# First weight tiles of the MLP in all five raw places, the next layer's conditioning weights two tiles later, and the last group's low parts in pairs

**Trace summary.** How to read it: one execution, slowest core, us unless ns; L and a number is a source line. 1 busy time by engine, 2 the same in 40 slices (tenths; PEclk the granted TensorE clock), 3 DMA queues, 4 the chain that set the end, 5 groups by cost and what they waited for, 6 DMA issues and landing times.

```text
span 3294.2 us, 40452 instructions
## 1 busy us (share of the span) xinstructions
PE 3177.3 (96%) x15213; PEld 2594.2 (79%) x15213; DVE 1853.5 (56%) x2507; ACT 972.2 (30%) x1771; POOL 1541.3 (47%) x1727
## 2 busy tenths in 40 slices
PE   8999999998899999999999999999979999999998
PEld 6888887676787888888778888867758888888887
DVE  7533246887546665555565332478864545555555
ACT  2100114666222222222220001256661222222223
POOL 3433332323453556666744333323334556666665
PEclk7999999999899999999999999999999999999999
DMA  7333621000522222111243345200005121111112
GB/s 262 118 114 129 188 75 39 1 1 1 198 63 73 83 76 66 52 52 52 74 146 97 121 141 173 58 20 1 1 15 203 48 61 52 52 52 52 52 52 96
DMA packets 294440, 264.16 MB, mean 80 GB/s; under 512 B 10347, under 2 KB 274791, under 8 KB 293736
## 3 DMA queue, kind: packets, MB, share of 16 engines
q1 hardware_dynamic: 279410, 207.66, 21.2%
q10 hardware_dynamic: 14838, 53.94, 4.3%
HBM read 223.81 MB, written 30.41 MB: 77 GB/s over the span
## 4 chain that ended last, share of the span: by engine, by line
PE 88%; DVE 7%; issue 2%; ACT 2%; POOL 0%; ACTq 0%; DVEq 0%; POOLq 0%
PE lin L1186 57%; PE lin L1535 16%; PE aux L1426 2%; DVE pTL L2117 2%; PE pv L1442 2%; PE pv L1443 1%; DVE negm L2093 1%; PE lin L1402 1%; PE lin L1403 1%; PE pv L1291 1%; ACT pTH L1753 1%; PE lin L1368 1%; PE lin L1236 0%; PE lin L1237 0%; PE lin L1238 0%
## 5 line engine op out<-in xcount | busy, mean ns | idle before, releaser
L1157 POOL TENSOR_SCALAR unit<-wraw 128x512 fp32r<-128x512 f32 x396 | 322.5, 814 | 1015.0 <-PE lin L1186 694.6
L1186 PE MATMUL lin<-hH,unit 128*128 128x512 f32 x2272 | 718.1, 393 | 11.5 <-POOL wlo L1159 6.1
L1186 PE MATMUL lin<-hL,unit 128*128 128x512 f32 x2272 | 712.8, 390 | 0.0
L1186 PE MATMUL lin<-hH,wlo 128*128 128x512 f32 x2272 | 712.3, 390 | 0.0
L1159 POOL TENSOR_TENSOR wlo<-wraw,unit 128x512 fp32r<-128x512 f32 x396 | 564.5, 1425 | 33.0
L1186 PEld LDWEIGHTS lin<-hH,unit 128*128 128x128 f32 x2272 | 424.8, 189 | 100.2 <-issue 8.0
L1186 PEld LDWEIGHTS lin<-hH,wlo 128*128 128x128 f32 x2272 | 427.8, 188 | 90.2
L1186 PEld LDWEIGHTS lin<-hL,unit 128*128 128x128 f32 x2272 | 428.1, 188 | 89.8 <-issue 0.2
L1535 PE MATMUL lin<-fH,unit 128*128 128x512 f32 x1568 | 486.0, 390 | 0.6 <-DVE xT L2253 0.6
L2253 DVE SCALAR_TENSOR_TENSOR xT<-lin,adac,xT 128x512 f32<-128x512 f32 x448 | 328.6, 748 | 180.5 <-PE lin L1535 176.0
L1103 POOL TENSOR_SCALAR prob<-prob,fac 128x640 f32<-128x640 f32 (+7 forms) x256 | 182.5, 713 | 441.3 <-DVE fac L2087 423.4
(11 more groups left out here) (282 smaller groups left out, 4479.3 us busy)
## 6 DMA issues: line engine op xcount, KB each, us to landing
wraw<-in_w_ff SPq DMA_DIRECT2D x136, 512.0 KB, 4.0
wraw<-in_w_ada SPq DMA_DIRECT2D x80, 512.0 KB, 3.7
wraw<-in_w_in SPq DMA_DIRECT2D x78, 512.0 KB, 5.0
wraw<-in_w_o SPq DMA_DIRECT2D x24, 512.0 KB, 3.9
adar<-in_w_ada SPq DMA_DIRECT2D x16, 512.0 KB, 11.6
x_keep<-xT ACTq DMA_DIRECT2D x4, 2048.0 KB, 8.6
mix_keep<-tmp ACTq DMA_DIRECT2D x16, 512.0 KB, 3.1
gate_keep<-ropes ACTq DMA_DIRECT2D x16, 512.0 KB, 6.7
```

Of the source, the lines that this page charges most:

```text
L1157: pool.tensor_scalar(high, raw, 1.0, 1.0, ALU.mult, ALU.mult).then_inc(w_hi, 1)
L1186: mm = pe.matmul(lin[c % 2][:, hf], w, m(k, hf), start=first, stop=last)
```

**Starting point.**

- time, median of 3 runs: 3293.94 us (3293.86 to 3295.71)
- the profiled execution's own time: 3295.99 us
- its span in the profile: 3294.2 us
- TensorE (PE) busy: 3177.3 us, 96%
- VectorE (DVE), GpSimd (POOL), ScalarE (ACT) busy: 56%, 47%, 30%
- mean granted TensorE clock: 0.986
- chain that ended last: 88% PE, 7% DVE, 2% issue, 2% ACT
- high part of half a weight tile, POOL L1157: 814 ns mean
- low part of half a weight tile, POOL L1159: 1425 ns mean
- an eviction of a product into x, DVE L2253: 748 ns mean
- load of a `w_ff1` or `w_ff2` tile, issue to landing: 4.0 us median

**Task.**

```python
for l in range(DEPTH):                                   # DEPTH = 2
    cond = silu(c) @ w_ada[l] + b_ada[l]
    sh_a, sc_a, ga_a, sh_m, sc_m, ga_m = split(cond, 6)
    h = rmsnorm(x, g_mix[l]) * (1 + sc_a) + sh_a
    mixed = token_mixer(h)                               # conv and attention branches
    x = x + ga_a * (mixed @ w_o[l])
    h = rmsnorm(x, g_mlp[l]) * (1 + sc_m) + sh_m
    x = x + ga_m * (square(relu(h @ w_ff1[l])) @ w_ff2[l])   # 1024 -> 4096 -> 1024
return rmsnorm(x, g_final)
```

**Modification.** The first two tiles of `w_ff1` are planned like the tiles of `w_o` before them (any of five raw places, high parts in units 0 to 3). The scheme with three raw places and eight units begins at tile 2, with its unit count set to 6. The 16 tiles of `w_ada` stand behind `w_ff1` tiles 2 to 17 where they stood behind 0 to 15, and VectorE's and TensorE's parts of them move by two tiles; VectorE's call ahead of the first group goes. The four high and low parts of the last group's hidden layer, one behind each pair on ScalarE and on VectorE, are made two at a time: high parts behind pairs 1 and 2, low parts behind pairs 2 and 3.

```diff
--- before.py
+++ after.py
@@ -80,6 +80,7 @@
                   0: {1: (0, 1), 2: (1, 2), 3: (2, 3), 4: (3, 4), 5: (4, 6), 6: (6, 7), 7: (7, 8)}}
 
 
+ADA_FROM = 2
 PRODUCTS = 7
 EVICTED = 8
 QUADS = KC // 2
@@ -160,7 +161,7 @@
         def ff1(fg):
             for f in range(FG * fg, FG * fg + FG):
                 dense("w_ff1", 0, P * f, [("f1", f)])
-                for g, t in [x for x in [next(ahead, None)] if x]:
+                for g, t in [x for x in [next(ahead, None) if f >= ADA_FROM else None] if x]:
                     tiles.append(("ada", layer + 1, g, t))
 
         ff1(0)
@@ -189,8 +190,8 @@
     at, unit, ff, held, count, made = 0, 0, False, {}, [0] * RAW, {"split": 0, "ada": 0, "pair": 0}
     for n, t in enumerate(TILES):
         name = t[6][0] if t[0] == "split" else None
-        if name == ("f1", 0):
-            ff = True
+        if name == ("f1", ADA_FROM):
+            ff, unit = True, UNITS_W - 2
         if name and name[0] == "f2":
             ff = False
         while ff and at % RAW not in RAW_FF or name == ("ua", 0) and at % RAW != RAW - 2:
@@ -1506,9 +1507,9 @@
                             if fg >= 2:
                                 all_evicted(fg - 2, f % FG)
                             dense(("f1", f), H, L)
-                        if f < len(ahead):
-                            ada(ahead[f])
-                        elif f == len(ahead):
+                        if ADA_FROM <= f < ADA_FROM + len(ahead):
+                            ada(ahead[f - ADA_FROM])
+                        elif f == ADA_FROM + len(ahead):
                             ada(None)
                     if fg == 5 and layer + 1 < DEPTH:
                         pe.wait_ge(par_in, 16 * N_ROWS * (layer + 2))
@@ -1854,8 +1855,9 @@
                     for q in range(QUADS):
                         if q:
                             forms_high(fg, q)
-                        if fg == NFG - 2:
-                            last_high(q)
+                        if fg == NFG - 2 and q < 2:
+                            last_high(2 * q)
+                            last_high(2 * q + 1)
                 act.wait_ge(hid_lo, HID_LAYER * (layer + 1))
                 n2 = n0 + 2
                 if n2 == LAST:
@@ -2190,7 +2192,7 @@
 
                 def ff1(fg):
                     for f in range(FG * fg, FG * fg + FG):
-                        if layer + 1 < DEPTH and f < ADA_FIRST * ADA_TILES and f % FG:
+                        if layer + 1 < DEPTH and ADA_FROM <= f < ADA_FROM + ADA_FIRST * ADA_TILES and f % FG:
 
                             ada()
                         freed(dve, ("f1", f))
@@ -2254,12 +2256,9 @@
                                                  scalar=adac[:, 5 * KC + i:5 * KC + i + 1], in1=xT[:, i, half[h]],
                                                  op0=ALU.mult, op1=ALU.add).then_inc(x_made, 1)
 
-                if layer + 1 < DEPTH:
-
-                    ada()
                 ff1(0)
                 for fg in range(NFG - 1):
-                    if layer + 1 < DEPTH and FG * (fg + 1) < ADA_FIRST * ADA_TILES:
+                    if layer + 1 < DEPTH and FG * (fg + 1) < ADA_FROM + ADA_FIRST * ADA_TILES:
 
                         ada()
                     hid_forms(fg)
@@ -2272,8 +2271,9 @@
                         mod(dve, 0).then_inc(next_cols, 1)
                     for q in range(QUADS):
                         add_products(fg, q)
-                        if fg == NFG - 2:
-                            last_low(q)
+                        if fg == NFG - 2 and q in (1, 2):
+                            last_low(2 * q - 2)
+                            last_low(2 * q - 1)
                 for i in range(FULL[0]):
                     add_squares(dve, n2, i - 1, None)
                     residual(("f2", NFG - 1, i), 5 * KC, i, X_NO[n2, i, None])
```

**Predicted.** TensorE, busy 96% of the span, was taken to bound the kernel, so only its own waits count. The terms 9 + 0 + 1.9, near 10.5 to 11 us won, gave 3283.5 us, with a range of 3279 to 3288 us.

**Outcome.** The kernel now needs 0.5% less time.

The changed kernel takes 3277.85 us (median of four runs, 3276.84 to 3278.76), the kernel before 3293.9 us beside it: a ratio of 0.995 with a 95% interval of 0.9938 to 0.9963, 16.0 us less. The profiled spans differ by 17.2 us (3294.2 and 3277.0).

The account below looks back on a forecast made before the run.

Parts of the forecast that it names:

- terms of 9, 0 and 1.9 us: Gains forecast at the first layer's tile 2 (9 us), the MLP openings (0) and the layers' ends (1.9 us).
- the openings of the MLP: First layer's tile 0: 2.3 us go, but it opens like the second: 1.5 us won to 1.9 lost, counted 0.
- The late squares of the second layer: Second layer's MLP opening: TensorE stands 0.8 us for the squares and falls to clock 0.50, costing some 3.4 us.
- the largest part: First layer's tile 2: the 6.1 us wait goes, and 2.8 us of low clock behind it; together 9 us.
- the ends of the layers: Both layers' last group: 2 x 2.6 and 1.7 us go, 4.2 and 0.8 us come back; net 1.9 us won.

**Why the prediction was right in its direction and too small.**

The kernel was forecast at 3283.5 us, 10.5 us faster (its terms of 9, 0 and 1.9 us add to 10.9), and measured 3277.85 us, 16.0 us faster. The step that failed is the one on the openings of the MLP. It said that the first layer, once its first tile no longer waits, would open as the second layer already does, stand for the squares and lose the clock, so that the 2.3 us won there would come to nothing; and of the second layer's own opening it said nothing, as if it would stay as it was. Neither happened. The first layer kept its gain of 2.65 us, and the second layer's opening became 4.35 us shorter, 28.9 to 24.5 us from tile 0 to tile 2. These 7.0 us were counted as nothing; with them the forecast would have been 3276.5 us. Two kernels that differ only in the raw places and units of the first two tiles show it in the times as well: 3287.71 us with those of before and 3279.49 us with the new ones, 8.2 us (of which some 1.6 us are a low clock behind tile 0 that the kernel before did not have).

**What was wrong in it.** The late squares of the second layer were read as what an opening without a wait costs. They were the cost of GpSimd. There, before the change, the first tiles' high parts went into places that were already free, so GpSimd split three tiles without a stop just while VectorE made the low parts of the norm. A low part took 1.83 us, and two took 2.50 us, where two take 1.63 us when GpSimd stops in between. The last piece of the residual began 3.3 us after tile 0's first matmul, TensorE waited twice 0.4 us for sums of squares, and its clock fell to 0.50. The change puts the first two tiles into the places of the last two w_o tiles, so that GpSimd must wait for each of these: two pauses of about 0.7 us. With nothing but two such waits added to the kernel before, GpSimd paused in the same way, the second layer's opening took 24.5 us at a clock of 1.00, and the kernel took 3289.81 us beside 3294.66 us. That is the cause of the second layer's part, shown; its size is less certain, since the same opening without the pauses took 27.3 us in one kernel and 28.9 us in two others, as the clock stayed low for a shorter or a longer time. That the first layer kept its gain for the same reason is read from its trace alone (GpSimd pauses of 0.76 and 0.72 us, and no wait for the squares); it was not tried by itself.

VectorE's rows tell which operations GpSimd hinders. The low part (two operands in SBUF) stretched from 0.75 to 1.83 us; the instructions beside it that take one operand from PSUM stayed at 0.73 to 0.75 us all the time. Not every overlap costs VectorE: at 2598.25 us in the kernel before a low part took 0.81 us, while GpSimd's high part beside it took 1.06 us, where others took 0.62 us. The Trainium skill, page "SBUF — State Buffer", section "Who interferes with whom", has the rule: "A DVE instruction with two SBUF inputs contends with a GpSimd instruction that reads SBUF". By that rule, which these rows bear out, the squares' sum (two tiles in SBUF) had to stretch as well: it took 1.09 to 1.78 us beside GpSimd and 0.68 us where GpSimd stood still (in the first layer of the kernel before).

**What was right: the largest part.** The 6.1 us wait at the third weight tile came from a w_ada tile in its raw place, which VectorE used only after the norm, and 14 matmuls at the low clock behind it cost 2.8 us more. Forecast 9 us, found 9.2 us. Moving the w_ada tiles alone took 7.0 us off (3287.71 beside 3294.66 us), with the wait gone; a low clock of its own behind tile 0 took some 1.6 us back. So by the traces over half of the gain has this cause, and it needs the order of the tiles, not the two more raw places.

**What was right: the ends of the layers.** Forecast was a net of 1.9 us: the waits for the last low part and a low clock go, and VectorE, held by two low parts in a row, makes TensorE wait 1.0 us twice in each layer. Found were waits of 0.99 and 0.78 us in each layer, and a net of -0.5 us in the first layer and 2.3 us in the second, 1.8 us. The waits were foreseen; that the sum comes so near is in part luck, for whether the clock falls behind a stop varied from trace to trace. In the times the part is not clear of noise: the low parts in pairs alone gave 3293.57 us beside 3294.66 us, a ratio of 0.9999 (0.999 to 1.0008); the change without them gave 3279.49 us, where the whole change gave 3277.85 us.

The main cause of the measured outcome is thus the openings of the MLP: 9.2 us at tile 2 of the first layer, 2.65 us at its tile 0 and 4.35 us in the second layer are 16.2 of the traces' 17.2 us. The ends add 1.8 us; 0.6 us are lost ahead of the first MLP, where the change touches nothing, and 0.4 us in the rest of that MLP.

**What to carry to other kernels.**

When a stage of one layer is taken as the model for another, ask first why it runs as it does: the second layer's wait was no property of an opening without a wait, but of what GpSimd did beside it, and the same edit changed that too. Work that an off-path engine does early is not free if it slows the engine on the path, as GpSimd's splits slowed VectorE's low part from 0.75 to 1.83 us here; a wait that holds it back can shorten the kernel. Where another engine frees a transfer's place late, try first to move what that engine holds to a later place in the order: here that alone removed the 6.1 us wait, without more buffers.

**What the runs showed of the hardware that was not expected.**

Two added waits on GpSimd took 4.85 us off the kernel. And the same stop of TensorE did not always cost the clock. Behind a wait of 2.30 us for tile 0 the granted clock was 1.00 in the kernel before and 0.57 with the w_ada tiles moved alone; behind a wait of 2.6 us for the last low part, in the kernel before, it was 1.00 in the first layer and 0.69 in the second; behind the same two stops of 0.4 us in the second layer's opening the windows read 0.50 and 0.67 in the kernel before, and 0.79 and 0.79 with the w_ada tiles moved alone. The window of the kernel before; the same window with the w_ada tiles moved alone read 0.57:

```profile
988.00:992.00 4.00, 4.00 (x28) 3.53 (x26) 0.00 (x0) 0.00 (x0) 3.71 (x4) 1.00 0.17 49
```

A forecast that prices the clock behind one stop from one trace is therefore uncertain by some 1.6 us for each such stop, and these runs give no way to tell which stop it will be.
